# First layer's attention: scores made once from split operands in class order, a maximum per group, groups merged by shares spread over the outputs

**Trace summary.** The page is one execution under the profiler, slowest core; times in us unless marked ns, Lnnn a source line. Parts: engine busy times, 40 slices in busy tenths (PEclk is TensorE's granted clock), DMA queues, the critical chain, the costliest instruction groups (busy, mean ns, idle before and its releaser), DMA issues.

```text
span 3142.1 us, 46473 instructions
## 1 busy us (share of the span) xinstructions
PE 2918.5 (93%) x18084; PEld 2814.4 (90%) x18084; DVE 1705.7 (54%) x2378; ACT 879.5 (28%) x1422; POOL 651.8 (21%) x302
## 2 busy tenths in 40 slices
PE   4999998999999879999999996969889999999997
PEld 4999997888877879999999995859889999999997
DVE  6877713232133275555555558679335556555555
ACT  3666521101101132212222224559222222221111
POOL 2111121000001032212222223226223222222120
PEclk7999998999888899999999998979899999999999
DMA  3222235033032344543433421144363333454341
GB/s 108 79 79 80 82 108 161 16 95 95 0 90 74 117 89 87 101 94 81 87 84 84 102 53 37 54 148 135 115 116 77 84 84 84 84 106 93 83 84 57
DMA packets 209710, 274.02 MB, mean 87 GB/s; under 512 B 13419, under 2 KB 181747, under 8 KB 207667
## 3 DMA queue, kind: packets, MB, share of 16 engines
q1 hardware_dynamic: 209618, 272.78, 34.9%
HBM read 236.71 MB, written 125.42 MB: 115 GB/s over the span
## 4 chain that ended last, share of the span: by engine, by line
PE 85%; DVE 7%; DMA 3%; ACT 1%; issue 1%; POOL 1%; SPq 0%; DVEq 0%; ACTq 0%; POOLq 0%
PE acc L379 22%; PE acc L381 22%; PE acc L380 22%; PE acc L1316 3%; PE acc L1340 3%; PE aux L1367 2%; DVE arena L608 2%; PE aux L1625 2%; PE acc L1346 1%; PE aux L1371 1%; PE acc L1612 1%; DVE arena L584 1%; PE acc L1595 1%; PE aux L663 1%; PE aux L662 1%
## 5 line engine op out<-in xcount | busy, mean ns | idle before, releaser
L379 PE MATMUL acc<-xh,w_hi 128*128 128x344 f32 x3504 | 1138.3, 325 | 62.5 <-DVE xl L562 35.7
L380 PE MATMUL acc<-xl,w_hi 128*128 128x344 f32 x3504 | 1129.6, 322 | 0.0
L381 PE MATMUL acc<-xh,w_lo 128*128 128x344 f32 x3504 | 1129.4, 322 | 0.0
L364 POOL TENSOR_TENSOR w_lo<-w_raw,w_hi 128x1024 fp32r<-128x1024 f32 x194 | 485.3, 2505 | 1785.3 <-ACT w_hi L354 1785.3
L379 PEld LDWEIGHTS acc<-xh,w_hi 128*128 128x128 f32 x3504 | 667.6, 191 | 80.8 <-issue 40.8
L381 PEld LDWEIGHTS acc<-xh,w_lo 128*128 128x128 f32 x3504 | 667.7, 191 | 0.0
L380 PEld LDWEIGHTS acc<-xl,w_hi 128*128 128x128 f32 x3504 | 667.6, 191 | 0.0
L866 DVE TENSOR_TENSOR hT<-hT,acc 128x1032 f32<-128x1032 f32 x184 | 226.1, 1229 | 388.8 <-PE acc L381 388.8
L354 ACT CAST w_hi<-w_raw 128x1024 fp32r<-128x1024 f32 x194 | 201.7, 1050 | 589.7 <-PE acc L381 502.6
L379 PE MATMUL acc<-f_hi,w_hi 128*128 128x344 f32 x1056 | 340.2, 322 | 11.1 <-DVE f_lo L1125 11.1
L381 PE MATMUL acc<-f_hi,w_lo 128*128 128x344 f32 x1056 | 339.8, 322 | 0.0
(11 more groups left out here) (246 smaller groups left out, 3399.7 us busy)
## 6 DMA issues: line engine op xcount, KB each, us to landing
out_a_w_sample<-in_cache_a_kv_w SPq DMA_DIRECT2D x23, 2848.0 KB
w_raw<-in_ffn_w_up SPq DMA_DIRECT2D x88, 512.0 KB, 3.8
scratch<-arena SPq DMA_DIRECT2D x46, 516.0 KB, 3.1
w_raw<-in_ffn_w_down SPq DMA_DIRECT2D x44, 512.0 KB, 3.5
w_raw<-in_a_w_in SPq DMA_DIRECT2D x36, 512.0 KB, 4.2
out_a_w_sample<-in_cache_a_kv_w SPq DMA_DIRECT2D x8, 2044.0 KB
arena<-in_cache_a_kv_w SPq DMA_DIRECT2D x24, 512.0 KB, 3.8
xl<-scratch SPq DMA_DIRECT2D x12, 512.0 KB, 10.2
```

The costliest lines, as they stand in the source:

```text
L364: pool.tensor_tensor(w_lo[:, slot, :], w_raw[:, slot, :], w_hi[:, slot, :].bitcast(F32), ALU.subtract).then_inc(lo_ready, 1)
L379: pe.matmul(out, whi, ahi, start=first, stop=False)
L380: pe.matmul(out, whi, alo, start=False, stop=False)
L381: return pe.matmul(out, wlo, ahi, start=False, stop=last)
```

**Starting point.**

| What | us |
|---|---|
| median of 3 runs | 3148.81 |
| time of the profiled execution | 3143.88 |
| its span | 3142.1 |
| TensorE busy (matmuls) in the span | 2918.5 (93%) |
| VectorE busy | 1705.7 (54%) |
| ScalarE busy | 879.5 (28%) |
| GpSimd busy | 651.8 (21%) |

**Task.**

```python
def softmax_lse(s):
    m = jnp.max(s, axis=-1, keepdims=True)
    e = jnp.exp(s - m)
    den = jnp.sum(e, axis=-1, keepdims=True)
    return e / den, (m + jnp.log(den))[..., 0]
...
    for g, (window, dil) in enumerate(A_GROUPS):
        q = rope(rms_norm(qkv[:, :, 0, g], q_g[g]), pos)
        k = rope(rms_norm(qkv[:, :, 1, g], k_g[g]), pos)
        v = qkv[:, :, 2, g]
        if caches is None:
            o, lse = dilated_attention_prompt(q, k, v, window, dil)   # query n reads keys n-m*dil, m <= window/dil
            keep = min(window, T)
            new = jnp.stack([k[:, T - keep:], v[:, T - keep:]], axis=1)   # an output: the last keys and values
...
    wts = jax.nn.softmax(jnp.stack(lses, axis=0), axis=0)      # the three groups' shares, per head and position
    o = jnp.einsum('gnthd,gnth->nthd', jnp.stack(outs, axis=0), wts.astype(outs[0].dtype))
    return o.reshape(n, T, A_HEADS * HEAD_DIM) @ w_out, rows
```

**Modification.** The four loops over pairs become one unrolled software pipeline of 40 units (10 per pair: 4 of group 0, 4 of group 1, 2 of group 2) in 50 steps. Keys and queries are reordered by residue class when they are split into high and low parts (ScalarE writes the high part, GpSimd the low). Scores are made once, 64 rows of each head, three products; VectorE adds the mask, scales by a negative factor and takes the minimum per query and group in one instruction; ScalarE's exponential is in place and leaves the row sum; TensorE turns the result and multiplies it with the values, and each group has outputs of its own. The minima and sums of a pair are turned, sent to DRAM in the order of positions and read back to 16 partitions; from them come each group's shares, which a matmul with a selection matrix spreads over the outputs' partitions; VectorE multiplies and GpSimd adds the groups. The small transposes of the conv tables move from behind the projection into its last chunks. The cos and sin tables lend their memory to the outputs and are loaded again. The sample attention waits for the last pair's merged output. The removed functions (`Mixer`, `Buffers`, `moves_*`, `attn_pe`, `attn_act`, `attn_dve`, `attn_pool` and the old `attn_a_sp`) are those printed above.

```diff
--- before.py
+++ after.py
...
+        A_UNITS = 10 * A_PAIRS
+        A_GRP = NG * A_PAIRS
+        A_FIRST, A_LEN = (0, 4, 8), (4, 4, 2)
+        K_JOBS = ((2, 0, 7, 1), (3, 1, 4, 4), (6, 2, 0, 4), (7, 2, 4, 4))
+        A_STEPS = A_UNITS + 10
...
+        def tiles_a(u):
+            x, v = group_a(u)
+            g = x % NG
+            if g == 0:
+                return [(2 * v + e, 2 * v + e, P * (2 * v + e), P * (2 * v + e - 1) if v + e else 0,
+                         2 * P * e + (0 if v + e else P), 2 * P if v + e else P) for e in range(2)]
+            if g == 1:
+                return [(2 * v + e, 4 * e + v, P * (2 * v + e), 2 * P * v, 2 * P * e + (0 if e else P),
+                         2 * P if e else P) for e in range(2)]
+            return [(4 * v + e, 4 * v + e, P * (4 * v + e), P * (4 * v + e), P * e, P) for e in range(4)]
...
+        def split_a_act(act, x, what):
+            hi, _ = rows_a(x, what)
+            if what == "k":
+                act.wait_ge(DA.k_in[x % 2], 16 * (x // 2 + 1))
+            else:
+                act.wait_ge(DA.q_in, 16 * (x + 1))
+            if x >= NG:
+                act.wait_ge(DA.scored, last_a(x - NG) + 1)
+            elif x:
+                act.wait_ge(w_used, U_AOUT)
+            for to, of in zip(views_a(x, what, hi, True), views_a(x, what, raw_a(x, what), False)):
+                ins = act.copy(to, of)
+            ins.then_inc(DA.kq_hi, 1)
...
+        def scores_a_pe(pe, u):
+            x, v = group_a(u)
+            if v == 0:
+                pe.wait_ge(DA.kq_lo, 2 * x + 2)
+            if u >= 2:
+                pe.wait_ge(DA.masked, masked_to(u - 2))
+            else:
+                pe.wait_ge(acc_evac, 3 * CH_B)
+            (qh, ql), (kh, kl) = rows_a(x, "q"), rows_a(x, "k")
+            for _, _, qc, kc, c, w in tiles_a(u):
+                for n, (q, key) in enumerate(((qh, kh), (ql, kh), (qh, kl))):
+                    for h in range(2):
+                        rows = slice(HD * h, HD * h + HD)
+                        mm = pe.matmul(acc[:, 2 * (u % 2) + h, c:c + w], q[rows, qc:qc + P], key[rows, kc:kc + w],
+                                       start=n == 0, stop=n == 2)
+            mm.then_inc(DA.scored, 1)
...
+        def mask_a_dve(v_, u):
+            x, v = group_a(u)
+            i, g = divmod(x, NG)
+            if u >= 3:
+                wait_job(v_, ("t", u - 3, 1))
+            if u % 10 == 0 and i >= 2:
+                wait_job(v_, ("stat", i - 2))
+            if u == 0:
+                v_.wait_ge(chunk_out, 3 * CH_B)
+            v_.wait_ge(DA.scored, u + 1)
+            for _, t, _, _, c, w in tiles_a(u):
+                m0 = 4 * P if g == 2 else 2 * P * g + 2 * P - w
+                mask = masks[:, m0:m0 + w]
+                for h in range(2):
+                    v_.tensor_tensor_reduce(a_s[:, u % 3, h, c:c + w], acc[:, 2 * (u % 2) + h, c:c + w], mask,
+                                            scale=-SCALE, scalar=top[:], op0=ALU.add, op1=ALU.min,
+                                            accum_out=stat_col(i, g, 0, h, t)).then_inc(DA.masked, 1)
...
+        def exps_a_act(act, u, e):
+            x, v = group_a(u)
+            i, g = divmod(x, NG)
+            tiles = tiles_a(u)
+            per = len(tiles) // 2
+            for n in range(per * e, per * e + per):
+                _, t, _, _, c, w = tiles[n]
+                for h in range(2):
+                    act.wait_ge(DA.masked, masked_to(u - 1) + 2 * n + h + 1)
+                    y = a_s[:, u % 3, h, c:c + w]
+                    act.activation(y, y, ACT.Exp, bias=stat_col(i, g, 0, h, t), scale=-1.0,
+                                   accum_out=stat_col(i, g, 1, h, t)).then_inc(DA.exped, 1)
...
+        def turn_a_pe(pe, u, e):
+            wait_bank_a(pe, ("t", u, e))
+            pe.wait_ge(DA.exped, masked_to(u - 1) + (e + 1) * len(tiles_a(u)))
+            for h in range(2):
+                for b, _, _ in turns_a(u, e):
+                    mm = pe.transpose(bank_a(("t", u, e))[:, 2 * P * h + P * b:2 * P * h + P * b + P],
+                                      a_s[:, u % 3, h, 2 * P * e + P * b:2 * P * e + P * b + P], ident)
+            mm.then_inc(DA.job, 1)
...
+        def probs_a(eng, copy, u, e, done):
+            wait_job(eng, ("t", u, e))
+            if u >= 2:
+                eng.wait_ge(DA.pv, 2 * (u - 2) + e + 1)
+            b0 = turns_a(u, e)[0][0]
+            to, of = [y.rearrange("p (h c) -> p h c", h=2)[:, :, P * b0:] for y in
+                      (a_pt[:, 2 * (u % 2) + e, :], bank_a(("t", u, e)))]
+            copy(to, of).then_inc(done, 1)
...
+        def values_a_pe(pe, u):
+            x, v = group_a(u)
+            g = x % NG
+            for e in range(2):
+                wait_emptied(pe, ("t", u, e))
+                if v == 0 and e == 0:
+                    wait_emptied(pe, ("v", x, 1))
+                if (v, e) == (0, 0):
+                    if x:
+                        pe.wait_ge(DA.o_act, x)
+                        pe.wait_ge(DA.cleared, 1)
+                        pe.wait_ge(tab_set, 6)
+                if (v, e) == ((2, 0), (0, 1), (1, 0))[g] and x:
+                    pe.wait_ge(DA.o_dve, x)
+                blocks = [(h, b, tq, tk) for b, tq, tk in turns_a(u, e) for h in range(2)]
+                for h, b, tq, tk in blocks:
+                    mine = [n for n in blocks if n[2] == tq]
+                    mm = pe.matmul(o_tile(g, tq), a_vt[:, x % 2, tk, HD * h:HD * h + P],
+                                   a_pt[:, 2 * (u % 2) + e, 2 * P * h + P * b:2 * P * h + P * b + P],
+                                   start=(h, b, tq, tk) == mine[0], stop=(h, b, tq, tk) == mine[-1],
+                                   skip_group_check=True)
+                mm.then_inc(DA.pv, 1)
...
+                i, r = divmod(k - 10, 10)
+                if 0 <= i < A_PAIRS and r == 2:
+                    wait_emptied(sp, ("stat", i))
+                    to = stats[i % 2]
+                    sp.dma_start(to[0], a_turn[0:32, :]).then_inc(DA.st_out, 16)
+                    for q in range(4):
+                        sp.dma_start(to[1].rearrange("a (x r n) -> r a x n", x=2, r=4)[q]
+                                     .rearrange("(a y) x n -> a (y x) n", y=4),
+                                     a_turn[32 + q:64:4, :].rearrange("p (x n) -> p x n", x=8)).then_inc(DA.st_out, 16)
+                    for q in range(4):
+                        sp.dma_start(to[2, 8 * q:8 * q + 8].rearrange("b (s n) -> s b n", s=8),
+                                     a_turn[64 + 8 * q:72 + 8 * q, :].rearrange("p (b n) -> p b n", b=8)) \
+                            .then_inc(DA.st_out, 16)
+                    sp.wait_ge(DA.st_out, 16 * 9 * (i + 1))
+                    if i:
+                        sp.wait_ge(DA.w_step, 8 * i)
+                    sp.dma_start(a_st, to.rearrange("g (w p) n -> p g w n", w=2)).then_inc(DA.st_in, 16)
...
+        def shares_dve(v_, i):
+            v_.wait_ge(DA.st_in, 16 * (i + 1))
+            if i:
+                wait_job(v_, ("w", i - 1, 2, 1))
+            n, s = a_st[:, :, 0, :], 8 * i
+            v_.tensor_tensor(a_min, n[:, 0], n[:, 1], ALU.min).then_inc(DA.w_step, 1)
+            v_.wait_ge(DA.w_step, s + 1)
+            v_.tensor_tensor(a_min, a_min, n[:, 2], ALU.min).then_inc(DA.w_step, 1)
+            v_.wait_ge(DA.w_step, s + 2)
+            v_.tensor_tensor(a_e, n, a_min.unsqueeze(1).to_broadcast([16, NG, P]), ALU.subtract) \
+                .then_inc(DA.w_step, 1)
+        def shares_act(act, i):
+            act.wait_ge(DA.w_step, 8 * i + 3)
+            act.activation(a_e, a_e, ACT.Exp, scale=-1.0).then_inc(DA.w_exp, 1)
+        def weights_dve(v_, i):
+            d, s = a_st[:, :, 1, :], 8 * i + 3
+            v_.wait_ge(DA.w_exp, i + 1)
+            v_.tensor_tensor(d, d, a_e, ALU.mult).then_inc(DA.w_step, 1)
+            v_.wait_ge(DA.w_step, s + 1)
+            v_.tensor_tensor(a_min, d[:, 0], d[:, 1], ALU.add).then_inc(DA.w_step, 1)
+            v_.wait_ge(DA.w_step, s + 2)
+            v_.tensor_tensor(a_min, a_min, d[:, 2], ALU.add).then_inc(DA.w_step, 1)
+            v_.wait_ge(DA.w_step, s + 3)
+            v_.reciprocal(a_min, a_min).then_inc(DA.w_step, 1)
+            v_.wait_ge(DA.w_step, s + 4)
+            v_.tensor_tensor(a_e, a_e, a_min.unsqueeze(1).to_broadcast([16, NG, P]), ALU.mult).then_inc(DA.w_step, 1)
+        def weigh_dve(v_, i, g):
+            for half in range(2):
+                cols = slice(HALF * half, HALF * half + HALF)
+                wait_job(v_, ("w", i, g, half))
+                v_.wait_ge(DA.o_act, NG * i + g + 1)
+                v_.wait_ge(DA.o_dve, NG * i + g + 1)
+                if g == 0:
+                    v_.wait_ge(DA.o_lo, 2 * i)
+                v_.tensor_tensor(a_og[g][:, cols] if g else a_mix[:, cols], a_og[g][:, cols],
+                                 bank_a(("w", i, g, half)), ALU.mult).then_inc(DA.out_dve, 1)
...
```

(183 more changed lines are left out.)

623 lines of the change are left out of this document (290 added, 333 removed).

**After the run.** The kernel now needs 6.2% less time.

| Kernel | median us | ratio to before (95% interval) | first sample score work, us into the span |
|---|---|---|---|
| before | 3148.0 | 1 | 988.30 |
| after | 2952.64 (2951.23 to 2955.09) | 0.9375 (0.9329 to 0.9421) | 804.02 |

A forecast was written before the change was run, and what follows sets the result against it. TensorE was taken to bound the first layer's attention before, ScalarE and TensorE after; 216 us for four pairs, 33 us end and 10 us filling gave a 259 us stage, saving 211 us: 2938 us (2900 to 2995 us).

The forecast's parts named there:

- removes the second scores, the mask and shift matmuls and that wait: First layer's attention: TensorE work and the wait for the maximum between a pair's halves go; the stage saves 211 us.
- priced from the second layer's attention: One unit on TensorE in the first layer's attention: 0.92 + 1.02 + 1.79 = 3.73 us, ten such units per pair.
- The stage was put at 259 us: First layer's attention, from the projection's last evacuation to the first sample attention work: 259 us instead of 470.4 us.
- 54 us per pair, 216 for four: Length of a pair in the first layer's attention, waits between engines included: 54 us, 216 us for four.
- Filling: Start of the first layer's attention: filling the pipeline was estimated at 10 us.
- the end 28.9 us: After the last unit: statistics to DRAM and back, shares, weights and split before the sample attention, estimated at 33 us.
- 47.4 us: TensorE's work per pair: ten units 37.3 us, 37 transposes 4.7 us, 24 spreading matmuls 5.4 us.
- 51 us: ScalarE's work per pair: exponentials at most 33.4 us plus some 31 copies of 512 columns, 17.7 us.
- at most 33.4 us: ScalarE per pair: 48 exponentials with their sums at 0.506 + 0.190 us, many of them narrower.
- plain copies at 0.572 us for 512 columns: ScalarE per pair: some 31 copies (probabilities, splits, keys, outputs) at 0.572 us each, 17.7 us.
- ScalarE and TensorE share the limit: First layer's attention: ScalarE at 51 us and TensorE at 47.4 us per pair both limit it, VectorE slightly lower.
- The way to the other side: Pipeline does not overlap: 40 units at about 12 us, stage 480 + 43 us, kernel 3200 us; slower by over 1%: 0.02.

**Why the prediction came out right, and where it was off.**

**The direction and the cause held: the kernel is faster because TensorE's work in the first layer's attention was taken out.** The forecast was 2938 us (2900 to 2995 us), the time is 2952.64 us, 195.4 us less than before. It rested on the claim that TensorE bounds the stage and makes every score twice, with a wait for the maximum in between. When only the first scores and the maxima were left out of the kernel before, with a constant in the maximum's place, it fell to 3007.77 us (ratio 0.960), and the sample attention began 128.3 us earlier. When in addition the scores read plain runs of columns, which leaves out the residue classes, it fell to 2970.36 us (0.9465), and the sample attention began at 803.14 us, where the changed kernel begins it at 804.02 us. The stretches from 520 us to that begin, in the same order from the kernel before to the changed kernel, show what went (busy us of TensorE, its weight loads, VectorE, ScalarE and GpSimd, then the granted clock):

```profile
520.00:988.30 468.30, 428.06 (x2339) 373.89 (x2339) 121.61 (x170) 60.34 (x90) 21.01 (x10) 0.91 0.22 67
```

```profile
520.00:859.96 339.96, 300.65 (x1614) 254.78 (x1612) 51.44 (x78) 60.72 (x91) 21.03 (x10) 0.85 0.31 92
```

```profile
520.00:803.14 283.14, 243.94 (x1615) 203.81 (x1614) 51.51 (x79) 60.34 (x90) 21.02 (x10) 0.93 0.37 111
```

```profile
520.00:804.02 284.02, 221.88 (x1769) 198.87 (x1768) 151.74 (x521) 166.42 (x497) 95.71 (x52) 0.85 0.39 116
```

TensorE's busy time fell by 127.4 us and by another 56.7 us, and its idle time stayed at 39 to 40 us. Leaving out these two things is therefore enough to shorten the stage by 185 us, and the change shortened it by 184 us. What the change does beyond them (scores from split operands with two heads side by side, masks on VectorE, overlap of units, shares per group, an end through DRAM) gave and took in equal measure: TensorE is busy for another 22 us less and idle for 23 us more (62.1 us). Only parts of that give and take were measured one by one. The two amounts belong to the old form of the kernel: put into the changed kernel, a second making of the scores cost 19.3 us.

**The forecast named the second making and missed the strided reads.** That the change "removes the second scores, the mask and shift matmuls and that wait" was the account of the gain; that groups 1 and 2 read every 4th or 8th column in their score matmuls was not in it. In the kernel before, at a granted clock of 1.00, a batch of four blocks took 1.05 us with plain columns and 2.02 us with every 4th or 8th. Taking this away was worth 56.8 us of stage, with the clock's rise from 0.85 to 0.93 in it; by the two durations alone it is 39 us. The sum came out near because the unit was priced from the second layer's attention, whose reads are plain. The Trainium skill, in "SBUF — State Buffer", section "Door 1: The DMA port swizzle", has a note that SBUF serves lines of 16 bytes and that each access that crosses to a new line pays; by that, a step of 4 fp32 values puts each element on a line of its own. The traces agree in that steps of 4 and 8 cost, 2.02 against 1.05 us; no run took a shorter step, so that the line is the reason is not shown.

**That the total came nearer than the stage is luck.** The stage was put at 259 us and took 283.6 us, 25 us more, but the total missed by 15 us only. Of the 195.4 us that were saved, 184.3 us lie ahead of the sample attention. In the profiled executions another 6.2 us lie behind it (2153.8 us before, 2147.6 us after), and the rest is the distance of these executions from the medians. No term of the forecast had these 11 us.

**The step that was off is the size of a pair: "54 us per pair, 216 for four".** From the first score (523.75 us) to the last value matmul (775.1 us) it was 251 us, and a steady pair took 64.3 us. Filling took 3.4 us, from TensorE's last projection matmul (520.4 us), where 10 us stood, and the end 28.9 us, to 804.02 us, where 33 us stood. The steady pair in the changed kernel:

```profile
609.10:673.39 64.29, 53.94 (x442) 48.39 (x441) 36.58 (x129) 41.75 (x125) 24.29 (x13) 0.90 0.39 119
```

TensorE was busy for 53.9 us, where 47.4 us stood, and idle for 10.4 us, where 54 us left 6.6. The granted clock was 0.90; the stretch from which the unit was priced had 1.00, and 47.4 us at 0.90 would be 52.7 us by my estimate. ScalarE was busy for 41.8 us, where 51 us stood, for its 48 exponentials with their sums took 22.9 us instead of "at most 33.4 us". So ScalarE did not have too much work in all; what the sum lacked is the lower clock and what ScalarE's order makes TensorE wait for. Two runs took parts of it away:

- The splits were counted as plain copies at 0.572 us for 512 columns, 1.14 us for 1,024. Those into class order take 2.07 us. With splits that leave the columns in order, the sample attention began 21.3 us earlier. GpSimd's low part of these splits got shorter with them (2.36 instead of 2.87 us), so the 21.3 us are not ScalarE's alone.
- ScalarE's waits were put at 3 us per pair, 54 against 51 us. The copy of a pair's first outputs waits for the pair before to be multiplied with its shares, up to 8.2 us a time, and holds up the exponentials behind it. With a second buffer for these outputs the sample attention began 9.3 us earlier; the 24.3 us of waiting went mostly into the next wait.

Together, added and not run at once, that is 30.6 of 35 us. The remaining few may be the clock, which no run isolated. Once per pair VectorE's chain of shares has to end before the spreading matmuls; TensorE was busy for 4.37 of the 6 us before that, and the 7 us behind it were granted 0.53 of the full rate, mostly the lower level of 1.2 GHz. The stretches around it in the changed kernel (the same columns) and two entries of its chain of waits, 16 passes of the same kind at a granted 0.57 and at 1.00:

```profile
599.00:605.00 6.00, 4.37 (x42) 3.95 (x40) 5.73 (x20) 1.86 (x8) 0.00 (x0) 1.00 0.33 125
605.00:612.00 7.00, 7.00 (x34) 6.64 (x35) 3.58 (x11) 2.90 (x5) 0.24 (x1) 0.53 0.01 2
```

```profile
604.98 3.32 PE acc L1461 x16
...
625.23 1.98 PE acc L1461 x16
```

**"ScalarE and TensorE share the limit" held in part.** With all scores made twice, 41 us of added matmuls, the stage grew by 19.3 us: TensorE has room for about half of them. With plain splits ScalarE was busy for 19.3 us less over the stage (147.1 instead of 166.4 us) and the stage shrank by 21.3 us, so the work that stands ahead of TensorE's scores shows in full. By busy time ScalarE, with 41.8 of 64.3 us, is no limit.

**The way to the other side did not come about.** It was a pipeline that does not overlap, with 12 us per unit; the 40 units came 6.3 us apart (251 us in all).

**What to carry to other kernels.**

Price a matmul by how it reads its operands, not only by its size: where the same operand is read many times at a step of 4 or 8 fp32 values, regrouping it once pays (strided reads made the stage 35.7 us longer here, a lower clock included, and the regrouping splits 21.3 us), but the engine that regroups pays the step too, and if it is on the path that price belongs in the sum. A sum of busy times is not yet a length: ScalarE had less work than forecast, and the pair was still longer. In an unrolled pipeline, look in each engine's program order for the buffer that the previous round still holds: a copy that waits for it holds back everything behind it. And before an overlap is given credit, run the old kernel with only the removed work left out: here, with the strided reads left out too, that came to the same length of the stage.

**What the runs showed of the hardware that was not expected.**

- ScalarE and TensorE pay about the same for SBUF reads of every 4th or 8th column: 2.07 against 1.03 us for a cast of 1,024 columns on ScalarE; on TensorE 1.71 against 0.89 us for the score matmuls of a unit of group 1 (every 4th column) and 3.06 against 1.49 us for one of group 2 (every 8th).
- TensorE did not pay for strided writes into PSUM. The value matmuls of groups 0 and 1 write every 8th or every 4th column in the changed kernel. A unit of group 0 takes 1.80 us for 16 passes in the chain and one of group 1 takes 1.34 us for 12, both 0.112 us a pass, like the second layer's 1.79 us for 16, whose outputs are plain runs. The same note in the Trainium skill's "SBUF — State Buffer" says that any non-contiguous access to PSUM slows matmuls significantly; for these writes the measurement says otherwise. The chain of the changed kernel, a unit of group 0 and one of group 1:

```profile
549.68 1.80 PE aux L1502 x16
...
574.70 1.34 PE aux L1502 x12
```

- The granted clock behind the stage differed between executions by more than the smaller effects here. In the 100 us behind the begin of the sample attention it was 0.77 to 0.81 in six of the eight profiled executions, and 0.66 and 0.64 in two: that of the kernel before without first scores and with plain columns, and that of the changed kernel with scores made twice. All eight make 12,776 TensorE passes from there to the end, and these two executions were the slowest of their four. They took 2174 and 2176 us for it, the others 2147 to 2154 us. Times of whole kernels that lie some 20 us apart can therefore hide or feign an effect of the stage.
